# Four runs of columns in turns in the wide pass of a split-precision gemm, and a narrow pass that writes pairs of columns

**Trace summary.** One profiled execution on the slowest core, in us unless ns is written; L12 is line 12 of the kernel. 1 busy time (PEld: TensorE's weight loads), 2 busy tenths in 40 slices (PEclk: granted clock), 3 DMA queues, 4 the chain that ended last, 5 costly groups with the idle time before them and its releaser, 6 DMA issues.

```text
span 2539.5 us, 41323 instructions
## 1 busy us (share of the span) xinstructions
PE 2525.6 (99%) x14843; PEld 2297.6 (90%) x14843; DVE 1808.0 (71%) x2126; ACT 1329.6 (52%) x1598; POOL 83.7 (3%) x81
## 2 busy tenths in 40 slices
PE   9999999999999999999999999999999999999998
PEld 8899999999999999999999999999999898898997
DVE  7668877667666678866797666666788866575665
ACT  6547555444444445544675555555554344444444
POOL 1000020000000002200000000000210000000000
PEclk9999999999999999999999999999999999999999
DMA  7764666666666666776466666666666666666665
GB/s 233 211 197 148 208 198 199 204 197 203 203 200 199 201 202 194 221 218 191 150 191 200 206 200 198 198 198 206 199 192 214 212 200 203 203 201 200 198 206 166
DMA packets 462940, 505.83 MB, mean 199 GB/s; under 512 B 17963, under 2 KB 415544, under 8 KB 462712
## 3 DMA queue, kind: packets, MB, share of 16 engines
q1 hardware_dynamic: 461548, 502.83, 63.3%
q10 hardware_dynamic: 1292, 1.65, 0.2%
HBM read 502.31 MB, written 3.68 MB: 199 GB/s over the span
## 4 chain that ended last, share of the span: by engine, by line
PE 97%; DVE 2%; DMA 1%; issue 0%; ACT 0%; SPq 0%; ACTq 0%; DVEq 0%
PE acc L599 53%; PE acc L601 26%; PE acc L613 5%; PE acc L615 5%; PE acc L614 5%; DVE ytok L1690 1%; DVE wsp L1261 1%; DMA xtok<-in_x 0%; PE misc L744 0%; DMA raw<-in_w_mlp_down 0%; PE misc L865 0%; PE misc L729 0%; PE misc L698 0%; PE misc L746 0%; PE misc L851 0%
## 5 line engine op out<-in xcount | busy, mean ns | idle before, releaser
L1261 DVE TENSOR_TENSOR wsp<-raw,wsp 128x1024 fp32r<-128x1024 f32 x944 | 1163.9, 1244 | 502.3 <-ACT wsp L913 471.4
L599 PE MATMUL acc<-xs,wsp 128*128 128x512 f32 x4224 | 1390.8, 383 | 1.7 <-issue 1.7
L913 ACT ACTIVATE wsp<-raw 128x1024 fp32r<-128x1024 f32 x944 | 992.2, 1058 | 669.3 <-PE acc L601 411.2
L601 PE MATMUL acc<-xs,wsp 128*128 128x256 f32 x4224 | 1151.4, 273 | 0.0
L599 PEld LDWEIGHTS acc<-xs,wsp 128*128 128x128 f32 x4224 | 798.3, 189 | 114.4 <-issue 2.6
L601 PEld LDWEIGHTS acc<-xs,wsp 128*128 128x128 f32 x4224 | 810.9, 192 | 0.6
L599 PE MATMUL acc<-hs,wsp 128*128 128x512 f32 x1536 | 504.2, 382 | 0.0
L601 PE MATMUL acc<-hs,wsp 128*128 128x256 f32 x1536 | 418.7, 273 | 0.0
L599 PEld LDWEIGHTS acc<-hs,wsp 128*128 128x128 f32 x1536 | 290.3, 189 | 40.4
L601 PEld LDWEIGHTS acc<-hs,wsp 128*128 128x128 f32 x1536 | 294.9, 192 | 0.0
L1271 DVE TENSOR_TENSOR z<-acc,corr 128x512 f32<-128x512 f32 x203 | 163.8, 807 | 153.0 <-ACT corr L924 152.9
(11 more groups left out here) (242 smaller groups left out, 1472.9 us busy)
## 6 DMA issues: line engine op xcount, KB each, us to landing
raw<-in_w_in SPq DMA_DIRECT2D x224, 512.0 KB, 4.4
raw<-in_mlp_w_up SPq DMA_DIRECT2D x128, 512.0 KB, 4.1
raw<-in_mlp_w_down SPq DMA_DIRECT2D x128, 512.0 KB, 4.5
raw<-in_w_mlp_up SPq DMA_DIRECT2D x128, 512.0 KB, 4.0
raw<-in_w_mlp_down SPq DMA_DIRECT2D x128, 512.0 KB, 4.4
raw<-in_gla_w_in SPq DMA_DIRECT2D x96, 512.0 KB, 4.3
raw<-in_gla_w_out SPq DMA_DIRECT2D x32, 512.0 KB, 4.5
raw<-in_w_out SPq DMA_DIRECT2D x32, 512.0 KB, 4.1
```

Of the source, the lines that this page charges most:

```text
L599: pe.matmul(bank(g, j), w_part(0, slot)[:, t, cols], taking_turns(x[:, k0 + k]), start=start, stop=False, skip_group_check=True)
L601: ins = pe.matmul(acc[:, g, j, 1], w_part(1, slot)[:, t, cols], taking_turns(x[:, k0 + k, 0]), start=False, stop=stop, skip_group_check=True)
L913: act.activation(w_part(0, slot), raw[:, slot], ACT.Copy).then_inc(hi_done, 1)
L1261: dve.tensor_tensor(w_part(1, slot), raw[:, slot], w_part(0, slot).bitcast(F32), ALU.subtract).then_inc(lo_done, 1)
```

**Timings so far.**

| | before |
|---|---|
| time, median of 2 runs | 2541.93 us |
| span of the profiled execution | 2539.5 us |
| TensorE busy | 2525.6 us, 99% |
| TensorE weight loads (overlap the matmuls) | 2297.6 us, 90% |
| VectorE busy | 1808.0 us, 71% |
| ScalarE busy | 1329.6 us, 52% |
| wide matmuls of L599 in the trace, and as many of L601 | 6144 (from `xs` 4224, `hs` 1536, `mixs` 256, `ycs` 128) |
| granted TensorE clock | full speed in all 40 slices |
| ScalarE's copy L924 (`corr`), 203 in the trace | 597 ns mean, 288.8 us idle before them in all |
| VectorE's sum L1271 (`z`), 203 in the trace | 807 ns mean, 153.0 us idle before them in all |
| DMA: mean rate, share of 16 engines (queue 1) | 199 GB/s, 63.3% |

**Task.**

```python
h = h + _gla_mixer(_rmsnorm(h, gla_norm), gla_w_in, ..., gla_w_out)      # 2048 x 6160, 2048 x 2048
h = h + relu(_rmsnorm(h, mlp_norm) @ mlp_w_up)**2 @ mlp_w_down           # 2048 x 8192, 8192 x 2048
...
proj = rms_norm(x, norm_mix_g) @ w_in                                    # 2048 x 14336
x = x + (g_a * y_a + g_b * y_b + g_c * y_c) @ w_out
x = x + square(relu(rms_norm(x, norm_mlp_g) @ w_mlp_up)) @ w_mlp_down
return rms_norm(x, final_g)
```

**Modification.** The wide matmul reads its 512 columns from four runs of 128 in turns (both halves of the high part and both halves of the low part), where it read the high part's two halves in turns and then the low part's. So the bank holds its columns in another order: two of `s = 0`, two of `s = 1`, and so on. The narrow matmul reads as before and writes to the `s = 1` places, two adjacent columns out of every four. The copy and the sum read the accumulators accordingly; `corr` is now kept in order. The token passes stay as they are.

```diff
+    def four_streams(tile):
+        return tile.rearrange("p s (u i) -> p i (s u)", u=2)
+
+    def quads(g, j, s):
+        return bank(g, j).rearrange("p (i s u) -> p s i u", s=2, u=2)[:, s]
+
+    def quads_in_order(g, s):
+        return acc[:, g].rearrange("p j a b -> p j (a b)").rearrange("p j (i s u) -> p s j u i", s=2, u=2)[:, s]
+
@@ gemm
-                        pe.matmul(bank(g, j), w_part(0, slot)[:, t, cols], taking_turns(x[:, k0 + k]), start=start,
+                        pe.matmul(bank(g, j), w_part(0, slot)[:, t, cols], four_streams(x[:, k0 + k]), start=start,
                                   stop=False, skip_group_check=True)
-                        ins = pe.matmul(acc[:, g, j, 1], w_part(1, slot)[:, t, cols], taking_turns(x[:, k0 + k, 0]),
+                        ins = pe.matmul(quads(g, j, 1), w_part(1, slot)[:, t, cols], taking_turns(x[:, k0 + k, 0]),
                                         start=False, stop=stop, skip_group_check=True)
@@ ScalarE, after a block (twice)
-            act.activation(corr[:, g], acc[:, g, :, 1], ACT.Copy).then_inc(corr_ready, 1)
+            act.activation(halves(corr[:, g]), quads_in_order(g, 1), ACT.Copy).then_inc(corr_ready, 1)
@@ VectorE, after a block (twice)
-            dve.tensor_tensor(halves(z[:]), in_order(acc[:, g, :, 0]), in_order(corr[:, g]), ALU.add).then_inc(main_read, 1)
+            dve.tensor_tensor(halves(z[:]), quads_in_order(g, 0), halves(corr[:, g]), ALU.add).then_inc(main_read, 1)
```

**Predicted.** TensorE, 99% busy, was taken as the bound. Regaining 2 ns on each of 6144 wide matmuls, 12 us, with the gapped write and slower readers expected not to outweigh it, led to 2531 us, range 2506 to 2562.

**After the run.** The kernel now needs 13.5% more time.

| | before | after |
|---|---|---|
| time, median of 2 runs each | 2541.93 us | 2886.03 us |
| ratio to before, 95% interval | | 1.1352, 1.1334 to 1.137 |
| span of the profiled execution | 2539.5 us | 2883.3 us |
| TensorE busy | 2525.6 us, 99% | 2871.2 us, 100% |
| weight loads busy | 2297.6 us, 90% | 2304.5 us, 80% |

The change made the kernel 13.5% slower, 344 us.

What follows compares the result with a forecast made beforehand.

Steps and rivals of the forecast that it cites:

- What bounds the kernel: Whole kernel: TensorE, busy 99% of the span, bounds it; the two touched matmul lines are 79% of the chain of waits.
- The sum over 6144 pairs: Wide and narrow matmuls: gain per pair times 6144; 2 ns regained on each wide matmul gives 12 us.
- The step that failed: Wide matmul's read: four runs in one regular pattern should at least bring back 2 ns each, 12 us of gain.
- the restart of the turns at column 256: Wide matmul's old read: its turns restart there, and it lies 2 ns above the token passes.
- the excess over one column a cycle: Matmul pairs: 327 ns against 320 ns, 7 ns each, 45 us at most to return; wide matmul's share 33 us.
- the chance of 0.15 for slower: Whole kernel: chance of a slower result, beside 0.80 for within 2% and 0.05 for faster by over 2%.
- The rival: Narrow matmul's gapped write: slows from 107 towards 213 ns, up to 657 us, about 3200 us; chance of slower 0.15.
- The readers: ScalarE's copy (597 ns) and VectorE's sum (807 ns), reading every fourth column: even 300 ns more each stays in idle time.

**Why the prediction was wrong.**

**The main cause.** The wide matmul reads its 512 moving columns more slowly from four runs in turns than from two: 275 ns of the chain of waits for each, not 219, at the same full clock and with nothing to wait for. With this read alone changed, the kernel took 2885.83 us (one execution); the whole change took 2886.03 us. With this read alone put back in the changed kernel, it took 2541.61 us, a ratio of 0.9997 to the kernel before (0.9988 to 1.0007). That is 56.5 ns more for each of 6144 pairs of a wide and a narrow matmul, 347 us in all, and 344 us was lost.

**What bounds the kernel** was right: TensorE, and in it the distance from start to start of the two touched matmuls, not the lengths of their records. The sum over 6144 pairs was the right sum; the price put into it had the wrong sign and size, 2 ns of gain for 56 ns of loss.

**The step that failed:** the prediction priced the new read. The wide matmul lay 2 ns above the matmuls of the token passes (219 and 217 ns), and "Four runs in one regular pattern should at least bring that back", 12 us of gain. It carried a trend on, from 512 columns in order (230 ns) to two runs in turns (219 ns), to a point that no row showed. Those 230 ns were moreover of another matmul, with another weight tile; no run read the wide matmul's columns in order, so that two runs in turns are faster than plain order is itself not shown. Reading in turns, cheap at two runs, was not so at four, 275 ns, nor at eight, 532 ns. The cause that I named for the last 2 ns, the restart of the turns at column 256, was wrong also: with high and low part read in turns in one regular pattern of two runs, the wide matmul stayed at 218.8 ns and the kernel took 2543.08 us.

**One side of the risk was left out.** The prediction counted the excess over one column a cycle as something that a new read could only return, 45 us at most, and never priced a new read that is slower than the old. Only the write had a price on the side of a loss, so the chance of 0.15 for slower named nothing else, and the range, 2506 to 2562 us, left no room for the 56 ns.

**The rival was the wrong one.** It was said that the narrow matmul's write, in pairs of columns with gaps, might cost a second cycle for each column, up to 657 us. Alone it cost nothing: ratio 0.9997, and 273 ns for its record as before. The Trainium skill, in "PSUM — Partial Sum Buffer", section "Specifications (TRN2)", calls any non-contiguous access pattern there a significant slowdown for matmuls; this measurement differs, for adjacent pairs at least, and decides.

**The readers** were judged rightly: they do not reach the end. ScalarE's copy took 598 ns (before 597) and VectorE's sum 691 ns (before 807), and both stood idle longer before their work than before, 398 us against 289 and 263 against 153 in all.

**What stays open** is how the four runs cost. It is not the distance of 1024 bytes, which cost nothing with two runs (2543.08 us), and not mainly that the distances are multiples of 512 bytes: four runs 496 bytes apart still took 261 ns for 496 columns. Nor is it one cycle for each round through the four runs, or a price for each visit to a run that a second adjacent column makes good: pairs of columns from four runs took 502 ns, nearly twice as much as single ones. And it is not that other engines or the DMA get in the way: the wide matmuls of the changed kernel took 274.7 ns on average where VectorE and ScalarE were both idle and 274.8 ns where both worked throughout. They took 274.7 ns where hardly a DMA packet was under way (0.5 at a time or fewer) and 274.8 ns where there were more than 16. The Trainium skill, in "SBUF — State Buffer", section "Specifications (TRN2)", says that the memory is read in lines of 16 bytes, that at least two accesses in a row to one line are needed for full bandwidth, and that a step to another line has a penalty. The traces do not bear that out for this read: two runs in turns change the line at every column and need 1.03 cycles a column, four runs do so too and need 1.29, while pairs from four runs, with two accesses to each line in a row, need 2.36 (2.22 if one counts from start to start). Whether the number of runs, their distance or the form of the pattern makes eight runs so much worse than four was not separated.

**What to carry to other kernels.**

A matmul that streams at nearly one column a cycle has little to win from its moving read and much to lose: here 33 us lay on one side, all that the wide matmul took beyond one column a cycle, and 344 us, or 1936 us with eight runs, on the other. The order in which the moving columns are read is a cost of its own that no wait and no busy share shows; read it from the distance of one matmul to the next, over a whole pair, and try a new pattern alone before the layout of the results is rebuilt around it. Two runs in turns were safe at both distances tried; a pattern beyond what the rows show has no price until it is measured.

**What the runs showed of the hardware.**

- The moving read of 512 fp32r columns went at 1.03 cycles a column from two runs in turns, 1.29 from four, 2.49 from eight 256 bytes apart, and 2.36 from four by pairs of adjacent columns (by the chain of waits; 2.33 and 2.22 for the last two from start to start). That pairs should be worse than single columns I had not expected.
- The slow reads have a rhythm that is not in the program. With four runs the wide matmuls take 271, 272, 272, 280 and 278 ns in turn, again and again; by pairs of columns they take 475, 487, 516, 511, 476 and 552 ns, also again and again (98% and 97% of them are within 2 ns of the one five or six before). With two runs they take 218 to 220 ns throughout. What sets the rhythm is not known.
- A matmul that accumulates into two adjacent columns out of every four was as fast as one into 256 adjacent ones (record 273 ns both times, ratio of the kernels 0.9997).
- VectorE's sum of accumulators and copy took 691 ns in place of 807 ns. Either side of the change is enough for that. With the new write and the new readers but the old wide read, at the old speed of the kernel (2541.61 us), the sum took 690 ns; with the old write and readers and the wide read of four runs it took 700 ns. With the old write and readers and two runs read 1024 bytes apart it stayed at 804 ns. Why is open. The three lines, in this order:

```profile
L1283 DVE TENSOR_TENSOR z<-acc,corr 128x512 f32<-128x512 f32 x203 | 140.2, 690 | 156.4 <-ACT corr L936 156.2
L1275 DVE TENSOR_TENSOR z<-acc,corr 128x512 f32<-128x512 f32 x203 | 142.0, 700 | 263.4 <-ACT corr L928 263.2
L1275 DVE TENSOR_TENSOR z<-acc,corr 128x512 f32<-128x512 f32 x203 | 163.3, 804 | 153.7 <-ACT corr L928 153.6
```
